# Paged attention: the filling work of a feature tile in three column blocks and nine pieces

**Trace summary.** How to read it: one execution, slowest core, us unless ns; L and a number is a source line. 1 busy time by engine, 2 the same in 40 slices (tenths; PEclk the granted TensorE clock), 3 DMA queues, 4 the chain that set the end, 5 groups by cost and what they waited for, 6 DMA issues and landing times. The chain is left out here.

```text
span 3405.2 us, 60144 instructions
## 1 busy us (share of the span) xinstructions
PE 3125.6 (92%) x22058; PEld 2828.6 (83%) x22058; DVE 1256.1 (37%) x2337; ACT 975.5 (29%) x1945; POOL 926.8 (27%) x827
## 2 busy tenths in 40 slices
PE   7999998997898998788999899999895999998997
PEld 6999998996896898555888766666694999998997
DVE  6433333324307332555111133333445433333335
ACT  5333332001101111344100144444335333332002
POOL 0444442333120221022111111111072444442331
PEclk8999999998898999899999999999897999999998
DMA  6222224211102212211111388888542222214212
GB/s 224 77 75 75 75 82 146 96 57 33 33 25 64 56 38 66 99 51 42 38 50 37 99 292 288 295 285 297 181 116 96 77 75 75 75 63 171 96 57 80
DMA packets 305421, 362.60 MB, mean 106 GB/s; under 512 B 19232, under 2 KB 204012, under 8 KB 303988
## 3 DMA queue, kind: packets, MB, share of 16 engines
q1 hardware_dynamic: 301012, 352.12, 31.8%
q0 software_dynamic: 4256, 8.40, 0.8%
HBM read 314.24 MB, written 46.20 MB: 106 GB/s over the span
## 5 line engine op out<-in xcount | busy, mean ns | idle before, releaser
L801 PE MATMUL u_b<-xc_hi_f,u_w_hi 128*128 128x272 f32 x2464 | 715.0, 290 | 36.7 <-DVE br L900 15.3
L801 PE MATMUL u_b<-xc_lo_f,u_w_hi 128*128 128x272 f32 x2464 | 714.7, 290 | 0.0
L801 PE MATMUL u_b<-xc_hi_f,u_w_lo 128*128 128x272 f32 x2464 | 714.0, 290 | 0.0
L801 PEld LDWEIGHTS u_b<-xc_hi_f,u_w_hi 128*128 128x128 f32 x2464 | 466.6, 189 | 38.4 <-issue 38.3
L801 PEld LDWEIGHTS u_b<-xc_hi_f,u_w_lo 128*128 128x128 f32 x2464 | 466.0, 189 | 0.0
L801 PEld LDWEIGHTS u_b<-xc_lo_f,u_w_hi 128*128 128x128 f32 x2464 | 465.9, 189 | 0.0
L770 POOL TENSOR_TENSOR u_w_lo<-br,u_w_hi 128x512 fp32r<-128x512 f32 x231 | 299.1, 1320 | 338.2 <-ACT u_w_hi L822 338.2
L900 DVE TENSOR_TENSOR br<-br,u_b 128x272 f32<-128x272 f32 x440 | 184.4, 436 | 552.8 <-PE u_b L801 545.9
L834 ACT COPY br<-u_b 128x272 f32<-128x272 f32 x352 | 126.5, 385 | 424.6 <-PE u_b L801 423.4
L1082 DVE SCALAR_TENSOR_TENSOR br<-f_acc,br 128x1092 f32 x80 | 103.6, 1294 | 325.0 <-PE f_acc L214 325.0
L822 ACT CAST u_w_hi<-br 128x512 fp32r<-128x512 f32 x238 | 148.4, 624 | 93.7 <-PE u_b L801 82.2
(11 more groups left out here) (447 smaller groups left out, 6298.8 us busy)
## 6 DMA issues: line engine op xcount, KB each, us to landing
br<-cache_fox_k SPq DMA_DIRECT2D x256, 256.0 KB, 5.1
br<-cache_fox_v SPq DMA_DIRECT2D x256, 256.0 KB, 6.1
hid_d<-br SPq DMA_DIRECT2D x44, 544.0 KB, 3.2
mem<-w_ffn_down SPq DMA_DIRECT2D x80, 256.0 KB, 2.9
mem<-w_out SPq DMA_DIRECT2D x24, 512.0 KB, 4.1
mem<-w_ffn_gate SPq DMA_DIRECT2D x11, 1024.0 KB, 5.7
br<-w_ffn_up SPq DMA_DIRECT2D x11, 1024.0 KB, 5.4
br<-w_ffn_gate SPq DMA_DIRECT2D x11, 1024.0 KB, 5.7
```

The lines of the kernel that those rows point to most:

```text
L801: mm = nc.tensor.matmul(dst, wt[:, q, k, :], src[:, q, k, :], start=(k == 0 and x == 0 and q not in (3, 6)), stop=(k == H - 1 and x == 2), ...
```

**Timings so far.**

| what | before |
|---|---|
| time, median of 3 (lowest to highest) | 3402.86 us (3401.0 to 3404.48) |
| the profiled execution's own time; its span | 3406.99 us; 3405.2 us |
| TensorE busy over the span | 3125.6 us, 92% |
| granted TensorE clock, mean | 0.955 |
| sweep, 2075 to 2137 us (62.0 us): TensorE busy, clock | 58.60 us, 1.00 |
| the same stretch: DMA share, GB/s | 0.86, 288 |
| one output piece of 512 columns on TensorE | 3.60 us |
| last value loads, queue begins to issue at | 2412.59 us |

**Computes.**

```python
past_k = cache_fox_k[page_table].reshape(db, past_len, H_F, D_F)     # 8 x 4096 positions
past_v = cache_fox_v[page_table].reshape(db, past_len, H_F, D_F)
s = jnp.einsum('bqhd,bkhd->bhqk', qi, k) * scale + bias               # per head
o = jnp.einsum('bhqk,bkhd->bqhd', softmax(s), v)
fox_out = fo.reshape(B, L, FQ) @ w_fox_o                              # 512 -> 1024
g = jax.nn.sigmoid(gl + b_gate)                                       # gl = h @ w_in[gate columns]
mix = (g[:, :, 0] * ret_out + g[:, :, 1] * fox_out + g[:, :, 2] * mem_out) @ w_out
```

**Patch.** A tile's work is cut into three blocks of 364, 364 and 360 columns (the last is 296 prompt and 64 sample columns), and each block into three pieces: half of the gate's contraction, the other half, the output product. Each of the nine steps of a sequence then holds one piece; before, seven did. ScalarE reads the last block's gate in two instructions, one for the samples. The counts of `mixed` and `out_done` go from two to three a tile.

```diff
+    BLOCK = 364
+    PROMPT = [slice(x * BLOCK, min((x + 1) * BLOCK, TP)) for x in range(3)]
+    SIZE = [c.stop - c.start for c in PROMPT]
...
 def gate_part(j, x, ks):
-    cols = slice(x * 512, (x + 1) * 512) if x < 2 else slice(TP, T)
-    n = 512 if x < 2 else TS
+    cols = slice(x * BLOCK, min((x + 1) * BLOCK, T))
+    n = cols.stop - cols.start
...
 def out_part(j, x):
-    if 2 * j + x > 0:
-        pe.wait_ge(mixed, 2 * j + x)
+    if 3 * j + x > 0:
+        pe.wait_ge(mixed, 3 * j + x)
     for k in range(KB):
-        mm = nc.tensor.matmul(out_ps[:], wo[:, k, :], g.br[:, 8 + k, x * 512:(x + 1) * 512],
+        mm = nc.tensor.matmul(out_ps[:, 0:SIZE[x]], wo[:, k, :], g.br[:, 8 + k, PROMPT[x]],
...
 def fill(k):
     j, f = filler(k)
-    if f in (0, 3):
-        gate_part(j, f // 3, range(0, 4))
-    elif f in (1, 4):
-        gate_part(j, f // 3, range(4, KD))
-    elif f in (2, 5):
-        out_part(j, f // 3)
-    elif f == 6:
-        gate_part(j, 2, range(KD))
+    x, part = divmod(f, 3)
+    if part < 2:
+        gate_part(j, x, range(4 * part, 4 * part + 4))
+    else:
+        out_part(j, x)
...
 def gate_read(k):
+    if x == 2:
+        nc.scalar.activation(gt_s[:, j, :], gate_ps[:, SIZE[x]:SIZE[x] + TS], ACT.Tanh, ...)
+    nc.scalar.activation(gt[:, 0:SIZE[x]], gate_ps[:, 0:SIZE[x]], ACT.Tanh, ...).then_inc(gated, 1)
```

More of the change, by code:

```diff
@@ L2954, in weights @@
                     if j > 0:
-                        pool.wait_ge(mixed, 2 * j)
+                        pool.wait_ge(mixed, 3 * j)
                     pool.dma_start(wo[:], io["w_fox_o"][:, j * P:(j + 1) * P].rearrange("(k p) c -> p k c", p=P))\
@@ L3080, in fill @@
                     j, f = filler(k)
-                    if f in (0, 3):
-                        gate_part(j, f // 3, range(0, 4))
-                    elif f in (1, 4):
-                        gate_part(j, f // 3, range(4, KD))
-                    elif f in (2, 5):
-                        out_part(j, f // 3)
-                    elif f == 6:
-                        gate_part(j, 2, range(KD))
+                    if f is None:
+                        return
+                    x, part = divmod(f, 3)
[3 more added lines that the diff above has]
+                        out_part(j, x)
                 for k in range(STEPS_ALL + 4):
@@ L3110, in _ @@
                 pe.wait_ge(last_ok, 16)
-                pe.wait_ge(mixed, 2 * KD)
+                pe.wait_ge(mixed, 3 * KD)
                 for j in range(KD):
@@ L3158, in gate_read @@
                     j, f = filler(k)
-                    x = {1: 0, 4: 1, 6: 2}.get(f)
-                    if x is None:
+                    if f is None or f % 3 != 1:
                         return
+                    x = f // 3
                     act.wait_ge(gate_done, 3 * j + x + 1)
[L3163 to L3169, removed]
+                    if 3 * j + x > 0:
+                        act.wait_ge(mixed, 3 * j + x)
+                    if x == 2:
+                        nc.scalar.activation(gt_s[:, j, :], gate_ps[:, SIZE[x]:SIZE[x] + TS], ACT.Tanh, bias=half_bias[:, j:j + 1],
+                                             scale=0.5)
+                    nc.scalar.activation(gt[:, 0:SIZE[x]], gate_ps[:, 0:SIZE[x]], ACT.Tanh, bias=half_bias[:, j:j + 1],
+                                         scale=0.5).then_inc(gated, 1)
                 for k in range(STEPS_ALL + 4):
@@ L3185, in _ @@
                             end_weights(k // PIECES)
-                act.wait_ge(mixed, 2 * KD)
+                act.wait_ge(mixed, 3 * KD)
                 for k in range(SPLIT_EARLY):
@@ L3279, in add_mix @@
                     j, f = filler(k)
-                    if f not in (2, 5):
+                    if f is None or f % 3 != 2:
                         return
                     x = f // 3
-                    row = mix[:, j, x * 512:(x + 1) * 512]
-                    dve.wait_ge(out_done, 2 * j + x + 1)
+                    row, gate = mix[:, j, PROMPT[x]], gt[:, 0:SIZE[x]]
+                    dve.wait_ge(out_done, 3 * j + x + 1)
                     dve.wait_ge(gated, 3 * j + x + 1)
-                    nc.vector.scalar_tensor_tensor(gt, gt, 1.0, out_ps[:], ALU.add, ALU.mult).then_inc(half_ok, 1)
-                    dve.wait_ge(half_ok, 2 * j + x + 2)
-                    nc.vector.scalar_tensor_tensor(row, gt, 0.5, row, ALU.mult, ALU.add).then_inc(mixed, 1)
+                    nc.vector.scalar_tensor_tensor(gate, gate, 1.0, out_ps[:, 0:SIZE[x]], ALU.add, ALU.mult).then_inc(half_ok, 1)
+                    dve.wait_ge(half_ok, 3 * j + x + 2)
+                    nc.vector.scalar_tensor_tensor(row, gate, 0.5, row, ALU.mult, ALU.add).then_inc(mixed, 1)
                 spread_bias(0)
@@ L3310, in _ @@
                 dve.wait_ge(gated, 3 * KD)
-                dve.wait_ge(mixed, 2 * KD)
+                dve.wait_ge(mixed, 3 * KD)
                 for k in range(SPLIT_EARLY + 1):
@@ L3319, in _ @@
                                                 g.xh[:, k - 1, 0:4 * P].bitcast(F32), ALU.subtract)
-                dve.wait_ge(out_done, 2 * KD + 1)
+                dve.wait_ge(out_done, 3 * KD + 1)
                 flat = gt_s[:].rearrange("p j q -> p (j q)")
                 nc.vector.scalar_tensor_tensor(flat, flat, 1.0, out_ps[:], ALU.add, ALU.mult).then_inc(half_ok, 1)
-                dve.wait_ge(half_ok, 2 * KD + 2)
+                dve.wait_ge(half_ok, 3 * KD + 2)
                 nc.vector.scalar_tensor_tensor(mix[:, :, TP:T], gt_s[:], 0.5, mix[:, :, TP:T], ALU.mult, ALU.add)
```

**Outcome.** New time over old: 1.003, so close to no change.

The changed kernel takes 3411.23 us (median of 16; 3405.74 to 3423.34) against 3401.98 us (16; 3396.77 to 3407.22): ratio 1.003, 95% interval 1.0021 to 1.0039. It is slower by about 9 us. The profiled execution took 3415.69 us, its span is 3413.9 us. The profiled executions, one of each kernel, lie 4.5 and (before) 5.0 us above the medians; what follows is read from these two.

What follows compares the result with a forecast made beforehand. SyncE's queue, issuing every key and value load, was taken to bound the sweep, its length unchanged; at the end, 2 to 3 us less wait against 1 to 2 us of closing pieces gave about -1 us: 3402 us, 8 in 10 between 3394 and 3408.

Steps and rivals of the forecast that it cites:

- reaches the values sooner and waits there longer: In the 32-chunk cache sweep: TensorE, with its work evened out, gets to the value waits earlier and idles there longer.
- The loop keeps its length: Sweep over the cache: SyncE's queue sets the pace, so it stays 31 rounds of about 15.2 us.
- The rival: Reordering experiment's alternative: nine even pieces themselves cost the time; rounds stay 483 us or more, time about 3411 us.
- the last wait of SyncE's queue: At the sweep's end, final values: the queue's 4.7 us wait for TensorE can shrink by perhaps 2 to 3 us.
- the closing pieces: Last tile: a 2.0 us gate piece, a 2.1 us output piece and two VectorE passes, partly hidden, add 1 to 2 us.
- The removed work: TensorE work per tile: about 1.5 us at most goes away, the rest moves into steps that were empty.
- The strongest way to the other side: Final chain: closing pieces stand there fully at a lower clock, 4, 2 and 2 us, 3410 us; slower by over 0.2%: 0.12.

**Why the prediction was wrong.**

The forecast was 3402 us with a range of 3394 to 3408 and two chances in three for no difference; measured were 3411.23 us, 0.3% slower (1.0021 to 1.0039).

**The step that failed:** the forecast held that TensorE, evened out, "reaches the values sooner and waits there longer", and from that: "The loop keeps its length." The pace-setter had been read rightly for the kernel before: SyncE's queue went through 31 rounds of loads of 15.2 us each (16 loads a round) and waited for TensorE hardly at all: 2.5 us inside the sweep. (The forecast counted 1.5 of these; 1.0 us of waits for values was left out and changes nothing.) But the forecast counted TensorE's own work alone, as if nothing else could stop it. It passed over a line of the diff, GpSimd's wait on `mixed`, whose count goes from `2 * j` to `3 * j`. GpSimd works in the order of its program, and in it the load of the next tile's output weights, with that wait, stands ahead of the split of the next gate weights. The count moved the wait from the mix of a tile's sixth piece of work to that of its ninth. From there to the end of the second split it took 12.6 us at the change of tile looked at, TensorE had come to the gate piece that needs the second split after 9.1, and so it stalled 3.6 us there, and 22.0 us over seven changes of tile.

**The main cause, shown:** the gate weights of the next tile come late. With GpSimd's order alone altered, so that the split goes ahead and the wait for the mix falls behind the second half's load, the changed kernel took 3389.5 us instead of 3411.2, TensorE's wait for these weights was gone, and the rounds of loads took 467.8 us instead of 486.0, about as in the kernel before (470.7). That is the loop keeping its length, as forecast, once nothing holds TensorE up. The rival, that nine smaller pieces cost time in themselves, falls with it: with that order they are worth 12 us against the kernel before, and the traces put most of that into the end of the stage (26.4 us instead of 34.2), not into the sweep. With the same order in the kernel before, where no weights were late, nothing changed (ratio 0.9995, 0.9984 to 1.0006).

**Why 3 us of stalling became more.** At the change of tile looked at, behind a stall of 3.60 us the granted clock was 0.50 for 6 us, products of 364 columns came 0.30 us apart, where they came about 0.165 us apart without the stall, and the key blocks were turned about 6.2 us late. The keys' buffers are freed by those turns and the values' by the products behind them, so SyncE's queue, which had never waited inside the sweep for more than 0.6 us at a time, now waited 9.2 us for the turns and 8.1 us for the products; between the two traces the rounds grew by 15.3 us. The one change of tile at which the clock stayed at 1.00, behind a stall of 2.84 us, cost the queue nothing; the other six cost TensorE 4.0 to 6.2 us each and the queue 1.0 to 5.0. So the low clock, and not the stall alone, carried the delay to the loads, as far as seven cases of one trace show; no run held the clock fixed. The Trainium skill, "TensorE: Matmul & The Clock Gate", Part 1, names two states of the clock and calls the slow one the default, which activity lifts (a third it gives only for three or more busy cores of a die). The trace, of a kernel on one core, agrees with the two levels, 0.50 and 1.00.

The late split is not enough by itself: made late in the kernel before by another wait, it cost about 3 us (ratio 1.0017, 1.0004 to 1.0030). There the stalls for the second split were 1.4 to 2.7 us, the clock fell at three changes of tile of seven and was back for the turns, TensorE lost about 20 us in all against about 35 in the changed kernel, and SyncE's queue waited 4.6 us inside the sweep instead of 17.3. Which share of the difference goes to the longer stall, and which to the two steps that are now filled, was not taken apart.

**The end: direction right, reason only in part.** The stage's closing begins with the last value loads. The forecast let the last wait of SyncE's queue shrink by 2 to 3 us and put 1 to 2 us for the closing pieces against it. The wait went from 4.7 to 3.4 us, and the closing became 2.75 us shorter in all. Of that 2.1 us are the stage's last 64 products, 11.78 instead of 13.89 us, which the forecast did not count. Their granted clock was 0.60 instead of 0.50, and ahead of them the pieces that now lie at the end keep TensorE busier: 3.82 of 6 us instead of 2.45.

**The removed work: right in kind, small.** About 1.5 us of TensorE work a tile was to go at most. TensorE's busy time over the span fell by 8.1 us (3125.6 to 3117.5), but that holds products stretched by the lower clock. With GpSimd's order altered in both kernels it is 3117.2 us with the old pieces and 3100.9 with the new; less the 6.6 us by which the closing products got quicker, that leaves 9.7 us, about 1.2 us a tile.

**The strongest way to the other side had the time and not the reason.** It was the closing pieces, run at a lower clock, with 3410 us. The measured 3411 us came from changes of tile inside the sweep; the closing itself got faster.

**What to carry to other kernels.**

When work is spread into free steps, ask what those steps were used for: here another engine fetched and split the next weights while they lasted, done 12.4 us before TensorE came to use them, and no busy time of TensorE shows that. Follow every semaphore count that the diff alters to each engine that waits on it, and read what stands behind that wait in the engine's program order. A wait for the end of one tile belongs behind the preparations for the next, not ahead of them: the same nine pieces were 9 us slower than the kernel before with the wait ahead and 12 us faster with it behind.

**What the runs showed of the hardware.**

The same 64 products of 64 columns took 13.89 us in the kernel before and 7.33 us with the even pieces and the earlier split. Over these stretches the granted clock was 0.50 and 1.00. In the 6 us ahead of them TensorE was busy for 2.45 us before and for 3.57 us there; in the changed kernel, with 3.82 us busy ahead of them, the clock was 1.00 in the first 2 us of the products, 0.50 from 4 us on, and they took 11.78 us. With GpSimd's order altered and the old pieces they took 13.92 us. So filling work near a stage's end can pay by the clock of what follows it, and the same filling does not always buy the same. These are single traces, and no run varied the filling alone.

A stall of TensorE was followed by the lower clock at some changes of tile and not at others of about the same length: in the changed kernel 3.02 us by a mean of 0.52 over the next 6 us, 2.84 us by 1.00, 2.54 us by 0.72. The price of such a stall is thus read from each place of the trace, not from its length.

SyncE's queue issues nothing for about 6.06 us at the head of each round, where the program reads the 16 page numbers of the next loads. It is 6.05 to 6.20 us at every head between two rounds, in all five traces. In 31 rounds that is 188 us of a sweep of some 470 us, whatever TensorE's pieces were.
